# The small constant is added to the variance on VectorE; the Pool engine takes only the power

## The chip, the cores and the metric

The kernel runs on one core of one Trainium2 chip. The metric is device time in microseconds (us). Before the change the median of three runs is 1213.71 us, from 1210.83 to 1216.49. The profiled execution, from which every duration below comes, took 1214.21 us; its span from the first to the last instruction is 1212.4 us, so 1.8 us lie around the span.

In what follows PE is TensorE's matmul side and PEld its weight loads, DVE is VectorE, ACT is ScalarE, POOL or Pool is GpSimd, SP is SyncE (here only a DMA queue).

## The reference

Two decoder layers over 512 tokens of width 1024. Layer 0 mixes tokens by a gated MLP, layer 1 by sparse attention over a compressed key/value latent; behind each mixer come a layer norm, a mixture of 32 experts (two per token), a second layer norm and a gated addition. What the change touches is the norms:

```python
def _layer_norm(x, g, b, eps=1e-5):
    mu = jnp.mean(xf, axis=-1, keepdims=True)
    var = jnp.mean(jnp.square(xf - mu), axis=-1, keepdims=True)
    return ((xf - mu) * lax.rsqrt(var + eps)).astype(x.dtype) * g + b

def _rms_norm(x, g, eps=1e-6):
    ms = jnp.mean(jnp.square(xf), axis=-1, keepdims=True)
    return (xf * lax.rsqrt(ms + eps)).astype(x.dtype) * g

    v = _layer_norm(v, vn_g, vn_b)                    # layer 0, inside the mixer
    c_kv = _rms_norm(c_kv, kv_g)                      # layer 1, inside the mixer
        x = _layer_norm(ALPHA * x + mix, ln1_g[i], ln1_b[i])
        x = _layer_norm(ALPHA * x + ffn, ln2_g[i], ln2_b[i])
```

## The kernel before, in words

The 512 tokens lie in four tiles of 128, one token per partition, so every norm is done four times. There are five layer norms (the one in layer 0's mixer, and two per layer): 20 calls of `normalize`. The RMS norm of layer 1 is four more, written out in `attention_v`.

Each engine runs its own program in the order in which it is written; nothing reorders it. Engines wait for each other by semaphores: `then_inc` raises one when an instruction is done, `wait_ge` holds the engine's queue until a value is reached. `link` does both on one engine: it makes the next instruction of this engine wait for this one to be done.

`normalize` on DVE works as follows. Two `bn_stats` (L1480) and one `bn_aggr` (L1482) give mean and variance in `mv`, and `bn_aggr` raises `var_ready`. DVE then waits for its own `var_ready` and runs the centring (L1485): tile minus mean, times the gain, 128x1024. The Pool engine, woken by the same `var_ready`, meanwhile runs `rstd_of_tiles`: it adds the small constant (L565, one element per partition) and raises the sum to the power minus one half (L566, a two-input instruction with the tile `minus_half`), which raises `rstd_ready`. DVE waits for that and runs the scaling (L1487): tile times `rstd`, plus the bias, 128x1024. That raises `ln_done`.

Where the norms stand:

- Norm of V, in layer 0's mixer (`norm_v`): between the products of the input matrix; PE needs its results only behind all of these.
- First norm of a layer: in a loop over `step`. PE computes a tile's output product, DVE adds it to X (L1528) and normalizes; PE turns the tile (L1038) one step later and computes the router's product (L1049).
- Second norm of a layer: `combine(i)` adds a token's two expert rows (L1597, L1598) and normalizes. Behind it DVE goes on with the splitting of weights (L1475), the gate's bias (L1619) and the splitting of turned tiles (L1469); Pool multiplies and adds the gated part (L689, L691) between its norm steps.
- RMS norm: ACT squares the latent with a running sum (L774), which raises `var_ready`; Pool scales and adds (L581) and takes the power (L582); DVE scales the router weights of the indexer (L1302) and the latent (L1303).

Of the kernel before, what the change touches and what calls it, by code (L numbers as in the profile page):

```python
# [12 lines left out]
ALU = mybir.AluOpType  # L13
ACT = mybir.ActivationFunctionType
AX = mybir.AxisListType

P = 128
# [110 lines left out]
def trunk(nc, x, p, a_w_in, a_b_in, a_vn_g, a_vn_b, a_w_s, a_b_s, a_w_out,  # L128
# [54 lines left out]
    with ctx:  # L183
        def sb(name, shape, dt=F32):
            return ctx.enter_context(nc.sbuf_tensor(name, shape, dt))
# [126 lines left out]
        WI = sb("WI", [P, NT, IH])  # L312
        bn = sb("bn", [P, 2, 6])
        mv = sb("mv", [P, 2])
        rstd = sb("rstd", [P, 1])
        minus_half = sb("minus_half", [P, 1])
        m8 = sb("m8", [P, 8])
        ss = sb("ss", [P, NT])
# [26 lines left out]
        rr_full = [sem(f"rr_full{i}") for i in range(NT)]  # L345
        rr_used, x_scaled = sem("rr_used"), sem("x_scaled")
        g_sig, ple_done = sem("g_sig"), sem("ple_done")
        var_ready, rstd_ready, rl_used, sel_mask = (sem(n) for n in ("var_ready", "rstd_ready", "rl_used", "sel_mask"))
        lg_ps, lg_read, lg_max, p_exp, p_norm = (sem(n) for n in ("lg_ps", "lg_read", "lg_max", "p_exp", "p_norm"))
        out_done = sem("out_done")  # L350
# [181 lines left out]
        def _(pool):  # L532
# [27 lines left out]
            def rstd_of_tiles(n):  # L560

                for _ in range(n):
                    rstds[0] += 1
                    pool.wait_ge(var_ready, rstds[0])
                    link(g.tensor_scalar(rstd[:], mv[:, 1:2], LN_EPS, None, ALU.add))  # L565
                    g.tensor_tensor(rstd[:], rstd[:], minus_half[:], ALU.pow).then_inc(rstd_ready, 1)  # L566

            drained(pool, jobs["ws", 1])
            g.affine_select(out=WCT, in_=WCT, compare_op=ALU.is_ge, fill=0.0, base=0,
# [5 lines left out]
            for l in range(DEPTH):  # L575
                if l == 1:

                    for i in range(NT):
                        rstds[0] += 1
                        pool.wait_ge(var_ready, rstds[0])  # L580
                        link(g.tensor_scalar(ss[:, i:i + 1], ss[:, i:i + 1], 1.0 / LAT, RMS_EPS, ALU.mult, ALU.add))  # L581
                        g.tensor_tensor(ss[:, i:i + 1], ss[:, i:i + 1], minus_half[:], ALU.pow).then_inc(rstd_ready, 1)  # L582

                    g.memset(SEL[0], 0.0).then_inc(chain_p, 1)
                    links[0] += 1
                    pool.wait_ge(chain_p, links[0])
                    g.affine_select(out=SEL[0], in_=SEL[0], compare_op=ALU.is_ge, fill=-BIG, base=0,
                                    pattern=[[-1, P]], channel_multiplier=1).then_inc(sel_mask, 1)
                    for qt in range(1, NT):
                        pool.wait_ge(rl_used, IH * qt)  # L590
                        own = SEL[qt][:, qt * P:]
                        g.affine_select(out=own, in_=own, compare_op=ALU.is_ge, fill=-BIG, base=0,
                                        pattern=[[-1, P]], channel_multiplier=1).then_inc(sel_mask, 1)
# [104 lines left out]
        def _(act):  # L698
# [67 lines left out]
            for l in range(DEPTH):  # L766
                if l == 1:
                    act.dma_start(KVG, b_kv_g[0].partition_broadcast(P)).then_inc(kvg_loaded, 16)
                    weights_high("b", 1, 1)
                    copy_job(KIT, "ki")  # L770
                    for i in range(NT):
                        job = jobs["ck", i]
                        src = take(job)
                        s.activation(JUNK[:, i, :], src[:, IH:IH + LAT], ACT.Square, accum_out=ss[:, i:i + 1]).then_inc(var_ready, 1)  # L774
                    weights_high("b", 1, 2)
                    weights_high("b", 1, 3, range(PARTS // 2))
                    for b in range(4):
                        copy_job(QIT[:, b, :], "qi", b)
                    n = 0
                    for qt in range(1, NT):  # L780
                        for h in range(IH):
                            nk = (qt + 1) * P
                            src = take(jobs["ix", qt, h])
                            if n >= 2:
                                act.wait_ge(rl_used, n - 1)
                            s.activation(RL[:, n % 2, 0:nk], src[:, 0:nk], ACT.Relu).then_inc(job_a, 1)
                            n += 1
                    weights_high("b", 1, 3, range(PARTS // 2, PARTS))
                    for cc in range(2):
                        copy_job(CKT[:, cc, :], "ct", cc)  # L790
                    for h in range(HEADS):
                        copy_job(AT[:, h, :], "q", h, scale=float(HD) ** -0.5)
                    for h in range(HEADS):
                        copy_job(KT[:, h, :], "k", h)
                    act.wait_ge(rl_used, n)
                    for kt in range(NT):
                        for hg in range(2):
                            copy_job(VR[:, kt, hg * BANK:(hg + 1) * BANK], "v", kt, hg)
                    for u, (qt, hg) in enumerate(UNITS):
                        nk = (qt + 1) * P  # L800
                        if u < PARTS:
                            weights_high("out", 1, 0, (u,))
                        for j in range(4):
                            act.wait_ge(lg_max, u + 1)
                            s.activation(PR[:, j, 0:nk], PR[:, j, 0:nk], ACT.Exp, bias=nmx[:, j:j + 1],  # L805
                                         accum_out=rs[:, j:j + 1]).then_inc(p_exp, 1)
                        for kt in range(1, qt + 1, 2):
                            copy_job(PT[:, kt, :], "tr", u, kt)
                        copy_job(AT[:, 4 * hg:4 * hg + 4, qt * P:(qt + 1) * P], "pv", u)
                    for i in range(NT):  # L810
                        high, values = row_halves("out", i)
                        act.wait_ge(job_a, jobs["pv", 2 * i + 1].nth)
                        s.activation(rounded(high), values, ACT.Copy).then_inc(rows_high, 1)
                        if i == 0:
                            weights_high("out", 1, 1)
# [479 lines left out]
        def attention_v(dve, v, link, take, weights_low):  # L1295
            weights_low("b", 1, 1)
            dve.wait_ge(kvg_loaded, 16)
            for i in range(NT):
                src = take("ck", i)
                norms[0] += 1  # L1300
                dve.wait_ge(rstd_ready, norms[0])
                v.tensor_scalar(WI[:, i, :], src[:, 0:IH], float(IH * ID) ** -0.5, None, ALU.mult)  # L1302
                v.scalar_tensor_tensor(CK[:, i, :], src[:, IH:IH + LAT], ss[:, i:i + 1], KVG, ALU.mult, ALU.mult).then_inc(job_v, 1)  # L1303
# [139 lines left out]
        def _(dve):  # L1443
# [33 lines left out]
            def normalize(t, gain, bias):  # L1477
# [1 line left out]
                for n in range(NB):  # L1479
                    last = v.bn_stats(bn[:, n, :], t[:, n * BANK:(n + 1) * BANK])  # L1480
                link(last)
                v.bn_aggr(mv[:], bn[:]).then_inc(var_ready, 1)  # L1482
                norms[0] += 1
                dve.wait_ge(var_ready, norms[0])
                link(v.scalar_tensor_tensor(t, t, mv[:, 0:1], gain, ALU.subtract, ALU.mult))  # L1485
                dve.wait_ge(rstd_ready, norms[0])
                v.scalar_tensor_tensor(t, t, rstd[:], bias, ALU.mult, ALU.add).then_inc(ln_done, 1)  # L1487
# [167 lines left out]
```

## Time and profile before

| | |
|---|---|
| median of three runs | 1213.71 us (1210.83 to 1216.49) |
| profiled execution | 1214.21 us, span 1212.4 us |
| mean granted clock of TensorE | 0.920 |
| DVE busy | 457.9 us, 38% of the span |
| Pool busy | 245.0 us, 20% of the span |
| Pool, adding the constant (L565) | 20 instructions, 26.3 us |
| Pool, the power (L566) | 20 instructions, 11.4 us |
| Pool, scale and add of the RMS norm (L581) | 4 instructions, 1.5 us |

Busy time says how long an engine worked, not whether anything waited for it. That is read from two views: the timeline of an engine, which gives each instruction's start and duration and, in square brackets, the idle time before it with the engine and line that ended it; and the chain of waits, which goes back from the last instruction of the program to whatever released each step. A step that is not in the chain can become shorter without moving the end.

### The profile page before, as it was taken

The page shows a single profiled execution, that of the slowest core. Times are in us where ns is not written, and L with a number is a line of the kernel's source. Part 1 is how long each engine was busy: PE and PEld are TensorE (multiplying, and loading weights), DVE is VectorE, ACT ScalarE, POOL GpSimd, SP SyncE. Part 2 cuts the span into 40 slices and gives each one's busy share as a digit, 9 for nine tenths or more (in the row PEclk, how much of TensorE's full clock was granted, in tenths as well). Part 3 has the DMA queues.
Part 4 walks back from the last instruction along what each step waited for, and adds up shares of the span by engine and source line. Part 5 has one row for each costly group of instructions (what it writes and reads, how often), then busy time and mean ns, then how long its engine had stood idle before and what let it go on. Part 6 is the DMA issues. An engine that isn't in the chain of part 4 may idle for free.

```text
span 1212.4 us, 15083 instructions
## 1 busy us (share of the span) xinstructions
PE 1001.7 (83%) x5700; PEld 673.6 (56%) x5700; DVE 457.9 (38%) x835; ACT 318.5 (26%) x569; POOL 245.0 (20%) x356
## 2 busy tenths in 40 slices
PE   5999988888787886597999868798798878789288
PEld 4886874544443443476867455686454444345176
DVE  3348645120101011864399645445321111101484
ACT  3432213222112122323351433412221212112221
POOL 0002112232222211162100000012132222221135
PEclk9999997899989898698999979897899999999789
DMA  9524127999999996336212200006699999999601
GB/s 337 172 78 165 53 114 286 334 387 383 401 389 402 402 396 231 137 123 218 71 69 72 102 1 1 35 35 248 224 389 382 395 404 391 398 388 380 245 3 67
DMA packets 63743, 282.18 MB, mean 233 GB/s; under 512 B 17105, under 2 KB 20305, under 8 KB 47313
## 3 DMA queue, kind: packets, MB, share of 16 engines
q1 hardware_dynamic: 42752, 245.41, 52.5%
q0 software_dynamic: 11392, 21.00, 5.3%
q10 hardware_dynamic: 9552, 15.14, 3.4%
q8 instruction: 30, 0.49, 0.2%
q14 instruction: 17, 0.13, 0.0%
HBM read 275.23 MB, written 23.07 MB: 246 GB/s over the span
## 4 chain that ended last, share of the span: by engine, by line
PE 54%; DMA 28%; DVE 7%; issue 5%; ACT 4%; POOL 1%; SPq 1%; POOLq 0%; DVEq 0%
DMA wa<-in_e_w_in 26%; PE ps L1174 9%; PE ps L1063 9%; PE ps L1065 9%; PE ps L1064 9%; PE ps L1188 4%; PE ps L1038 2%; PE ps L1012 2%; PE ps L1166 2%; ACT C L805 1%; PE ps L1049 1%; PE ps L955 1%; PE ps L980 1%; PE ps L972 1%; PE ps L1158 1%
## 5 line engine op out<-in xcount | busy, mean ns | idle before, releaser
L1174 PE MATMUL ps<-wa,XT 128*64 128x256 f32 x1984 | 253.0, 413 | 78.9 <-DMA wa<-in_e_w_in 76.6
L1174 PEld LDWEIGHTS ps<-wa,XT 128*64 128x64 f32 x1984 | 155.6, 149 | 197.4 <-issue 145.9
L1548 DVE TENSOR_TENSOR XT<-XT,ps 128x128 f32<-128x128 f32 x64 | 18.4, 288 | 394.0 <-ACT XT L850 394.0
L1188 PE MATMUL ps<-wb,XT 128*64 128x512 f32 x496 | 119.7, 605 | 0.0
L565 POOL TENSOR_SCALAR rstd<-mv 128x1 f32<-128x1 f32 x20 | 26.3, 1313 | 396.8 <-DVE mv L1482 396.8
L846 ACT ACTIVATE XT<-ps 128x256 f32<-128x256 f32 x64 | 24.5, 383 | 294.5 <-PE ps L1174 294.5
L1038 PE MATMUL ps<-ident,X 128*128 128x128 f32 x192 | 32.6, 329 | 68.4 <-issue 42.3
L1065 PE MATMUL ps<-wb_r,XT_r 128*128 128x512 f32 x192 | 75.7, 394 | 0.0
L1551 DVE COPY B<-ps 64x512 f32<-64x512 f32 x64 | 44.4, 694 | 76.7 <-PE ps L1188 76.7
L1038 PEld LDWEIGHTS ps<-ident,X 128*128 128x128 f32 x192 | 27.6, 170 | 74.5 <-issue 54.3
L1063 PE MATMUL ps<-wb_r,C_r 128*128 128x512 f32 x152 | 60.7, 399 | 7.4 <-DVE XT_r L1469 3.8
L610 POOL DMA_INDIRECT y_rows<-B,sts x60 | 56.2, 937 | 49.5 <-POOL sts L641 48.3
L605 POOL DMA_INDIRECT B<-x_rows,stg x56 | 53.5, 956 | 45.9 <-POOL stg L629 43.3
L856 ACT ACTIVATE B<-ps 64x512 f32<-64x512 f32 x64 | 37.6, 588 | 95.5 <-PE ps L1188 95.5
L1166 PEld LDWEIGHTS ps<-ident,B 64*128 64x128 f32 x512 | 37.3, 141 | 37.7 <-issue 37.7
L1166 PE MATMUL ps<-ident,B 64*128 64x64 f32 x512 | 46.1, 231 | 12.3 <-DMA B<-x_rows,idx_tok 12.3
L1188 PEld LDWEIGHTS ps<-wb,XT 128*64 128x64 f32 x496 | 30.2, 136 | 46.7 <-issue 46.7
L1064 PE MATMUL ps<-wa_r,B_r 128*128 128x512 f32 x128 | 52.3, 408 | 0.0
L1064 PE MATMUL ps<-wa_r,C_r 128*128 128x512 f32 x128 | 50.5, 395 | 0.0
L1064 PE MATMUL ps<-wa_r,XT_r 128*128 128x512 f32 x128 | 50.4, 393 | 0.0
L1475 DVE TENSOR_TENSOR wa_r<-wa,wb_r 128x1024 fp32r<-128x1024 f32 x40 | 47.6, 1217 | 2.4 <-ACT wb_r L744 2.4
L629 POOL COPY stg<-idx_tok 64x1 uint32 (+1 forms) x56 | 10.0, 178 | 190.2 <-PE ps L1166 190.2
(233 smaller groups left out, 1706.4 us busy)
## 6 DMA issues: line engine op xcount, KB each, us to landing
wa<-in_e_w_in SPq DMA_DIRECT2D x62, 2048.0 KB, 27.0
wb<-in_e_w_out SPq DMA_DIRECT2D x62, 1024.0 KB, 21.8
wa<-y_rows ACTq DMA_DIRECT2D x8, 1024.0 KB, 8.2
wa<-in_a_w_in SPq DMA_DIRECT2D x3, 2048.0 KB, 13.7
wa<-in_b_w_in SPq DMA_DIRECT2D x3, 2048.0 KB, 8.5
wa<-in_a_w_out SPq DMA_DIRECT2D x2, 2048.0 KB, 7.7
x_rows<-C ACTq DMA_DIRECT2D x8, 512.0 KB, 2.7
A<-in_e_w_in SPq DMA_DIRECT2D x2, 2048.0 KB, 9.2
```

The lines of the kernel that those rows point to most:

```text
L605: pool.indirect_dma_start(XG[s], None, x_rows, bass.IndirectOffsetOnAxis(ap=col, axis=0), bounds_check=last_tok, oob_is_err=False).then_in ...
L610: pool.indirect_dma_start(y_rows, bass.IndirectOffsetOnAxis(ap=col, axis=0), src, None, bounds_check=last_row, oob_is_err=False).then_inc( ...
L856: s.activation(YO[slot][:, 0:BANK], ps[0:BLK, 4 + 2 * k, :], ACT.Copy).then_inc(yo_a[l], 1)
L1038: last = nc.tensor.transpose(ps[:, 2 * (n % 2) + h, b * P:(b + 1) * P], src[:, k * P:(k + 1) * P], ident[:])
L1063: mm(bank, left_high, right_high, start=(k == 0), stop=False)
L1064: mm(bank, left_high, right_low, start=False, stop=False)
L1065: last = mm(bank, left_low, right_high, start=False, stop=(k == KD - 1))
L1166: last = nc.tensor.transpose(ps[:, k, b * BLK:(b + 1) * BLK], XG[slot][:, b * P:(b + 1) * P], ident[0:BLK, 0:BLK])
L1174: last = mm(ps[n * BLK:(n + 1) * BLK, 2 + k, 0:FF], XGT[k][:, c, :], tile[:, c, n * FF:(n + 1) * FF], start=(c == 0), stop=(c == KD - 1))
L1188: last = mm(ps[n * BLK:(n + 1) * BLK, 4 + 2 * k + n, :], HT[k][:, c, :], tile[:, c, n * BANK:(n + 1) * BANK], start=(c == 0), stop=(c == 1))
L1475: v.tensor_tensor(rounded(values), values, rounded(high), ALU.subtract).then_inc(wgt_low, 1)
L1551: return v.tensor_copy(YO[slot][:, BANK:], ps[BLK:2 * BLK, 5 + 2 * k, :])
```

## The change

On DVE, `bn_aggr` is now linked and followed by an addition of the constant into a new tile `var`, which raises `var_ready`; the centring has no wait of its own any more. On Pool, the addition is gone and the power reads `var`. For the RMS norm, ACT's square raises a new semaphore `sq_ready`, DVE waits for it, scales and adds and raises `var_ready`; on Pool only the power is left.

```diff
@@ Pool, layer norm
                     pool.wait_ge(var_ready, rstds[0])
-                    link(g.tensor_scalar(rstd[:], mv[:, 1:2], LN_EPS, None, ALU.add))
-                    g.tensor_tensor(rstd[:], rstd[:], minus_half[:], ALU.pow).then_inc(rstd_ready, 1)
+                    g.tensor_tensor(rstd[:], var[:], minus_half[:], ALU.pow).then_inc(rstd_ready, 1)
@@ Pool, RMS norm
                         pool.wait_ge(var_ready, rstds[0])
-                        link(g.tensor_scalar(ss[:, i:i + 1], ss[:, i:i + 1], 1.0 / LAT, RMS_EPS, ALU.mult, ALU.add))
                         g.tensor_tensor(ss[:, i:i + 1], ss[:, i:i + 1], minus_half[:], ALU.pow).then_inc(rstd_ready, 1)
@@ ACT, RMS norm
-                        s.activation(JUNK[:, i, :], src[:, IH:IH + LAT], ACT.Square, accum_out=ss[:, i:i + 1]).then_inc(var_ready, 1)
+                        s.activation(JUNK[:, i, :], src[:, IH:IH + LAT], ACT.Square, accum_out=ss[:, i:i + 1]).then_inc(sq_ready, 1)
@@ DVE, RMS norm
                 src = take("ck", i)
+                dve.wait_ge(sq_ready, i + 1)
+                v.tensor_scalar(ss[:, i:i + 1], ss[:, i:i + 1], 1.0 / LAT, RMS_EPS, ALU.mult, ALU.add).then_inc(var_ready, 1)
                 norms[0] += 1
                 dve.wait_ge(rstd_ready, norms[0])
@@ DVE, normalize
                 link(last)
-                v.bn_aggr(mv[:], bn[:]).then_inc(var_ready, 1)
+                link(v.bn_aggr(mv[:], bn[:]))
+                v.tensor_scalar(var[:], mv[:, 1:2], LN_EPS, None, ALU.add).then_inc(var_ready, 1)
                 norms[0] += 1
-                dve.wait_ge(var_ready, norms[0])
                 link(v.scalar_tensor_tensor(t, t, mv[:, 0:1], gain, ALU.subtract, ALU.mult))
                 dve.wait_ge(rstd_ready, norms[0])
```

In the program's order the change looks as follows. First DVE in the first norm of V, before the change (A is the tile, LNG and LNB its gain and bias; the brackets hold the semaphores an instruction waits for):

```order
L1480 BN_STATS bn<-A 128x6 [waits z_done]
L1480 BN_STATS bn<-A 128x6
L1482 BN_AGGR mv<-bn 128x2 [waits chain_v]
L1485 SCALAR_TENSOR_TENSOR A<-A,mv,LNG 128x1024 [waits var_ready]
L1487 SCALAR_TENSOR_TENSOR A<-A,rstd,LNB 128x1024 [waits rstd_ready,chain_v]
```

and the same place after it:

```order
L1481 BN_STATS bn<-A 128x6 [waits z_done]
L1481 BN_STATS bn<-A 128x6
L1483 BN_AGGR mv<-bn 128x2 [waits chain_v]
L1484 TENSOR_SCALAR var<-mv 128x1 [waits chain_v]
L1486 SCALAR_TENSOR_TENSOR A<-A,mv,LNG 128x1024
L1488 SCALAR_TENSOR_TENSOR A<-A,rstd,LNB 128x1024 [waits rstd_ready,chain_v]
```

One small instruction stands between the aggregation and the centring; the centring follows it without a wait. On Pool, the end of the first norm's four steps and the loads behind them, before:

```order
L569 AFFINE_SELECT C<-C 128x1024 [waits chain_p,job_a]
L565 TENSOR_SCALAR rstd<-mv 128x1 [waits var_ready]
L566 TENSOR_TENSOR rstd<-rstd,minus_half 128x1 [waits chain_p]
...
L558 DMA LNG<-in_ln_g 128x1024 [waits ln_done]
L558 DMA LNB<-in_ln_b 128x1024
```

and after:

```order
L569 AFFINE_SELECT C<-C 128x1024 [waits chain_p,job_a]
L566 TENSOR_TENSOR rstd<-var,minus_half 128x1 [waits var_ready] x4
L559 DMA LNG<-in_ln_g 128x1024 [waits ln_done]
L559 DMA LNB<-in_ln_b 128x1024
L566 TENSOR_TENSOR rstd<-var,minus_half 128x1 [waits var_ready] x4
```

The power now waits for `var_ready` itself; the two loads of the next gain and bias keep their place. Last, DVE at the RMS norm of the first tile, before (CK is the latent, WI the indexer's weights):

```order
L1475 TENSOR_TENSOR wa_r<-wa,A_r 128x1024 [waits wgt_high] x4
L1302 TENSOR_SCALAR WI<-ps 128x8 [waits rstd_ready,job_done,kvg_loaded]
L1303 SCALAR_TENSOR_TENSOR C<-ps,ss,C 128x256
L1302 TENSOR_SCALAR WI<-ps 128x8 [waits rstd_ready,job_done]
L1303 SCALAR_TENSOR_TENSOR C<-ps,ss,C 128x256
```

and after:

```order
L1476 TENSOR_TENSOR wa_r<-wa,A_r 128x1024 [waits wgt_high] x4
L1300 TENSOR_SCALAR ss<-ss 128x1 [waits sq_ready,job_done,kvg_loaded]
L1303 TENSOR_SCALAR WI<-ps 128x8 [waits rstd_ready]
L1304 SCALAR_TENSOR_TENSOR C<-ps,ss,C 128x256
L1300 TENSOR_SCALAR ss<-ss 128x1 [waits sq_ready,job_done]
```

Here the small instruction stands behind the four splittings of weights, where DVE before only waited.

## Rows read from the trace of the kernel before

**Rows 1.** The page: the chain that ended last, its shares of the span by engine.

```profile
PE 54%; DMA 28%; DVE 7%; issue 5%; ACT 4%; POOL 1%; SPq 1%; POOLq 0%; DVEq 0%
```

**Rows 2.** DVE's timeline, a first norm: start us, duration us, line, operation, [idle before].

```profile
136.93 0.21 DVE L1482 BATCH_NORM_AGGREGATE mv<-bn 128x2 f32<-128x12 f32 x1
137.18 1.28 DVE L1485 SCALAR_TENSOR_TENSOR X<-X,mv,LNG 128x1024 f32<-128x1024 f32 x1
139.31 1.28 DVE L1487 SCALAR_TENSOR_TENSOR X<-X,rstd,LNB 128x1024 f32<-128x1024 f32 x1 [0.85 <-POOL rstd L566]
```

**Rows 3.** Pool's timeline in the same norm.

```profile
137.24 1.31 POOL L565 TENSOR_SCALAR rstd<-mv 128x1 f32<-128x1 f32 x1 [26.61 <-DVE mv L1482]
138.63 0.57 POOL L566 TENSOR_TENSOR rstd<-rstd,minus_half 128x1 f32<-128x1 f32 x1
```

**Rows 4.** Single lines of Pool: count, ns min/median/max, first and last start.

```profile
L565 POOL TENSOR_SCALAR rstd<-mv x20: 1310/1312/1319, 81.5 to 1185.3; 128x1 f32<-128x1 f32 x20
...
L581 POOL TENSOR_SCALAR ss<-ss x4: 190/190/931, 575.2 to 583.7; 128x1 f32<-128x1 f32 x4
```

**Rows 5.** Timelines of DVE and Pool, first tile of the RMS norm.

```profile
571.41 4.63 DVE L1475 TENSOR_TENSOR wa_r<-wa,A_r 128x1024 fp32r<-128x1024 f32 x4 [7.48 <-ACT A_r L744]
...
575.16 0.93 POOL L581 TENSOR_SCALAR ss<-ss 128x1 f32<-128x1 f32 x1 [14.67 <-ACT B L774]
```

**Rows 6.** Timelines of DVE and Pool, third tile of layer 0's second norm.

```profile
520.17 2.22 DVE L1487 SCALAR_TENSOR_TENSOR X<-X,rstd,LNB 128x1024 f32<-128x1024 f32 x1 [0.83 <-POOL rstd L566]
...
520.04 1.27 POOL L689 TENSOR_TENSOR B<-B,C 128x512 f32<-128x512 f32 x1
521.39 2.14 POOL L691 TENSOR_TENSOR X<-X,B 128x512 f32<-128x512 f32 x1
...
525.09 1.28 POOL L691 TENSOR_TENSOR X<-X,B 128x512 f32<-128x512 f32 x1
```

**Rows 7.** Two small instructions on DVE's timeline, without a wait between them.

```profile
187.96 0.17 DVE L1372 TENSOR_TENSOR XT<-C,XT 128x16 f32<-128x16 f32 x1
188.05 0.17 DVE L1373 TENSOR_SCALAR XT<-XT 128x16 f32<-128x16 f32 x1
```

**Rows 8.** The chain, first norms: start us, us, what.

```profile
139.31 1.30 DVE X L1487
140.66 1.09 PE ps L1038 x8
...
154.50 0.87 PE ps L1038 x8
...
178.92 1.30 DVE X L1487
```

**Rows 9.** DVE's timeline: layer 0's first norm, second tile; layer 1's second norm, first tile.

```profile
151.68 1.29 DVE L1487 SCALAR_TENSOR_TENSOR X<-X,rstd,LNB 128x1024 f32<-128x1024 f32 x1 [0.84 <-POOL rstd L566]
...
1149.77 1.28 DVE L1487 SCALAR_TENSOR_TENSOR X<-X,rstd,LNB 128x1024 f32<-128x1024 f32 x1 [0.85 <-POOL rstd L566]
```

**Rows 10.** The chain, the second norms of layers 0 and 1.

```profile
506.95 1.28 DVE X L1487
...
520.17 2.23 DVE X L1487
...
537.01 0.87 PE ps L1038 x8
...
1151.15 1.96 PE ps L1038 x8
...
1175.38 0.24 PE ps L1065
...
1177.02 0.69 DVE B L1619
```

**Rows 11.** The chain's shares by line, 60 to 110 and 575 to 604 us.

```profile
by line: PE ps L1064 33.6%; PE ps L1065 33.5%; PE ps L1063 33.1%
...
by line: PE ps L1065 33.9%; PE ps L1063 33.6%; PE ps L1064 33.4%
```

More of the change, by code:

```diff
@@ L314, in trunk @@
         mv = sb("mv", [P, 2])
-        rstd = sb("rstd", [P, 1])
+        var, rstd = sb("var", [P, 1]), sb("rstd", [P, 1])
         minus_half = sb("minus_half", [P, 1])
@@ L347, in trunk @@
         g_sig, ple_done = sem("g_sig"), sem("ple_done")
+        sq_ready = sem("sq_ready")
         var_ready, rstd_ready, rl_used, sel_mask = (sem(n) for n in ("var_ready", "rstd_ready", "rl_used", "sel_mask"))
```

## The prediction

> **What bounds the kernel now.** I read the chain of waits first. By engine it is PE and weight transfers; DVE has 7% of it, Pool 1% [rows 1]. The Pool instruction that goes has 26.3 us of busy time, so most of that time can't be on the path, and the question is what one norm loses by it and how many of the 24 norms the end waits for.
>
> Next the timelines of one norm. The aggregation ends at 137.14 (136.93 + 0.21), the centring runs from 137.18 to 138.46, the scaling starts at 139.31: DVE stands idle for 0.85 us [rows 2]. On Pool the addition runs from 137.24 to 138.55 and the power from 138.63 to 139.20; 0.11 us later DVE scales [rows 2, 3]. So the addition lies almost wholly beside the centring, which DVE must do anyway. Of its 1.31 us only the last 0.09 stick out behind the centring.
>
> Then the single lines. This addition of one element per partition takes 1310 to 1319 ns in all 20 norms, while the very similar one of the RMS norm takes 190 ns as the median of four calls and 931 in the longest [rows 4]. The long one started at 575.16, under DVE's splitting of weights, which has two SBUF operands as the centring has and ended at 576.04 (571.41 + 4.63); the addition ended at 576.09 [rows 5]. I read both as one thing: Pool's instruction is held until DVE's two-operand instruction is through, and then does its own work.
>
> How far behind, three rows tell. The addition of own time 0.19 ended 0.09 behind the centring [rows 2, 3] and 0.05 behind the splitting [rows 5]. Pool's X addition, 1.28 when undisturbed, took 2.14 under the scaling that ended at 522.39 (520.17 + 2.22): it ended at 523.53, 1.14 behind [rows 6]. A held Pool instruction thus ends its own time less 0.10 to 0.14 us behind the DVE instruction that holds it.
>
> **One layer norm, step by step.**
>
> The DVE addition. It is a 128x1 instruction; the nearest rows are 128x16 ones of 0.17 us, the second of which started 0.09 behind the first, without a wait between them [rows 7]. The centring has no wait in the new order, so the addition shifts it by 0.09; the link behind the aggregation costs the 0.04 that the centring's wait costs today (137.14 to 137.18) [rows 2]. Upper end: the centring starts only when the addition has ended and a wait is paid, 0.17 + 0.04 = 0.21. Lower end 0.08, the shortest step between two rows. I take 0.09.
>
> The Pool addition goes. The power becomes ready when the DVE addition ends, 0.17 behind its start, plus the 0.06 or more that Pool took to wake (137.24 against 137.18) [rows 2, 3]. The centring started 0.09 behind that start, some 0.14 before Pool is there. So the centring holds the power as it held the addition. Own time 0.57 [rows 3], less 0.12 (middle of 0.10 and 0.14): the power ends 0.45 behind the centring, the scaling starts 0.11 later. The idle time of 0.85 becomes 0.56. What is late next is the same power, now held in the addition's place. Bounds for its end: 0.43 behind the centring, and 0.65 (the whole 0.57 after a start 0.08 behind, the gap that rows 3 show between Pool's two instructions).
>
> The sum for one norm: 0.85 - 0.56 - 0.09 = 0.20 us gained. Best case 0.85 - 0.54 - 0.08 = 0.23 gained; worst case 0.85 - 0.76 - 0.21 = 0.12 lost.
>
> The rule that speaks against a larger gain is in the Trainium skill, page "SBUF — State Buffer", section "Who interferes with whom": a DVE instruction with two SBUF inputs contends with a GpSimd instruction that reads SBUF, the first to start keeps the shared pair for the whole instruction, and the other fully blocks. The trace agrees as far as the holding goes (1310 ns against 190). Taken by its word, "whole instruction", the power would start behind the centring's end and take its 0.57, and a norm would gain 0.85 - 0.68 - 0.09 = 0.08; the held rows, which end 0.10 to 0.14 earlier than that, decide for 0.20.
>
> A second rule of the Trainium skill stands on the page "VectorE: DVE Perf Modes", section "The DRAIN you can't avoid": the next operation starts only when the pipeline of the last is empty. By it the shift would be the 0.17 of the DVE addition and a norm would gain 0.12; the two rows that start 0.09 apart [rows 7] disagree, and I follow them.
>
> **How many norms count.** Norm of V, four: none; the chain from 60 to 110 us is matmuls alone [rows 11]. First norms, four per layer: the first and the last tile count, since PE turns the tile as soon as the scaling ends (139.31 + 1.30, then 140.66) [rows 8]; the second's scaling ends at 152.97, PE comes to it at 154.50 [rows 8, 9], and the third is placed alike. That is two per layer. Second norm of layer 0: the first three, the second and third of which are in the chain; the fourth ends before PE's turning at 537.01, which follows on matmuls [rows 10]. The first hides in a piece named "issue"; its counterpart in layer 1 ends at 1151.05 and PE starts at 1151.15 [rows 9, 10]. Second norm of layer 1: all four. In the middle the chain shows PE, but PE is through at 1175.62 and the next gate bias starts on DVE at 1177.02, behind its scaling [rows 10]; so DVE's own sequence from the first norm on sets that time, by 1.4 us, and the two inner norms (0.4 together) count in full. In all 2 + 3 + 2 + 4 = 11.
>
> RMS norm, four: none. From 575 to 604 us the chain is matmuls alone [rows 11]. The first DVE addition stands behind the four weight splittings to 576.04, as Pool's held one practically did [rows 5]; what is queued behind the new wait is L1302, which already waited for Pool. At a cost of at most 0.21 a tile, with PE not waiting, this is zero.
>
> What stays: where Pool has a gate product ready behind the power, that product starts before the scaling and holds it (2.22 instead of 1.28) [rows 6]. The power still precedes the scaling by 0.11 us and the gate product by less, so this 0.94 us remains in the norms that have it now.
>
> **Sum.** 11 x 0.20 = 2.2 us gained. The profiled execution took 1214.2, so 1212.0 is the forecast; that execution stood 0.5 above the median of the runs shown, 1213.7. With the bounds of a norm: 11 x 0.23 = 2.5 gained to 11 x 0.12 = 1.3 lost, 1211.7 to 1215.5.
>
> **Rivals.**
>
> *The power isn't held.* It would be done under the centring, and the scaling would follow with a gap of 0.04: a norm gains 0.85 - 0.04 - 0.09 = 0.72, eleven gain 7.9, and the time is 1206.3. For it: an addition and a power need not read alike. Against it: all 20 additions were held, and every instruction of Pool's that met a two-operand DVE instruction in these rows ended behind it.
>
> *Slower: two instructions in a row where one was hidden.* Place: between aggregation and scaling. The new addition delays the centring by its full 0.21, and the power, the long one of the two, shows its whole 0.57 plus 0.08 behind it. It decides where shift and new idle time together exceed 0.85; with 0.21 + 0.76 the eleven norms lose 1.3 us, 1215.5. For it: the hidden part of the pair goes and the visible part stays. Against it: the held rows and the 0.09 step.
>
> *The gain doesn't arrive.* PE or the weight stream takes up the slack: the nine norms besides V's that are off the path (five layer norms, four RMS) show how close PE's time lies, and the expert stage ends on weight transfers. Then about 1214.
>
> Pool coming first is no rival of its own: the centring would wait instead for the power's 0.45 or so, and the scaling follow at once, which makes the same sum.
>
> **How the numbers follow.** Forecast 0.70, not arriving 0.12, slower 0.10, not held 0.08. One run scatters by nearly 3 us to either side of the median (1210.8 to 1216.5), so half of that for a median of runs goes on each end of 1211.7 to 1215.5; the lower end is drawn out further towards 1206.3: 1208.5 to 1216.8. About 0.5%, 6.1 us, is what a measurement of this kernel can tell from no change: below 1207.6 lies nearly all of the case "not held" and a trace of scatter, 0.09; above 1219.8 nothing but scatter on the slower case, 0.03; the rest is 0.88.
>
> **What would show it.** Right: a power of about 1.6 us, from 0.14 behind the centring's start to 0.45 behind its end (1.28 - 0.14 + 0.45); an idle time of 0.5 to 0.6 before the scaling; a centring that starts 0.13 (0.04 + 0.09) behind the aggregation's end. Wrong: a power of 0.57 under the centring with no idle time before the scaling (then the time is that of the first rival); a centring that starts 0.2 or more behind the aggregation; a gate product that now meets other scalings; a norm of the inner tiles in the chain.

## The result, and the profile after

The changed kernel takes 1207.91 us (median of 22 runs, 1206.31 to 1212.04), the kernel before beside it 1211.48 us (22 runs, 1205.85 to 1216.49). The ratio is 0.9969 with a 95% interval of 0.9958 to 0.9981: faster by 3.6 us by the medians and 3.8 by the ratio, within 2.3 to 5.1. That is less than the 0.5% that the prediction took as the least that can be told from no change; with 22 runs of each kernel the interval still leaves no change out. The forecast was 1212.0 us and a gain of 2.2; the measured time lies 0.6 us below the low end of the range, 1208.5.

The profiled execution of the changed kernel took 1209.16 us, its span is 1207.0 us against 1212.4. Its lines stand a number off those of the kernel before (L1484 is the new addition, L1486 the centring, L1488 the scaling, L566 the power).

First one norm, the first tile of layer 0's first norm: DVE's and Pool's timelines of the changed kernel (start us, duration us, line, operation, [idle time before it and what ended it]). They answer to [rows 2, 3].

```profile
137.12 0.21 DVE L1483 BATCH_NORM_AGGREGATE mv<-bn 128x2 f32<-128x12 f32 x1
137.37 0.15 DVE L1484 TENSOR_SCALAR var<-mv 128x1 f32<-128x1 f32 x1
137.44 1.27 DVE L1486 SCALAR_TENSOR_TENSOR X<-X,mv,LNG 128x1024 f32<-128x1024 f32 x1
139.24 1.28 DVE L1488 SCALAR_TENSOR_TENSOR X<-X,rstd,LNB 128x1024 f32<-128x1024 f32 x1 [0.53 <-POOL rstd L566]
...
137.60 1.52 POOL L566 TENSOR_TENSOR rstd<-var,minus_half 128x1 f32<-128x1 f32 x1 [27.61 <-DVE var L1484]
```

The power, 0.57 us before, now takes 1.52 because it lies under the centring. It ends at 139.12, 0.41 behind the centring's end (137.44 + 1.27). From the aggregation's end to the scaling's start it is 1.91 us (137.33 to 139.24); it was 2.17 (137.14 to 139.31). So a norm gains 0.26 us. All 20 norms are alike in this, as the single lines of Pool and DVE show (count, ns min/median/max):

```profile
L566 POOL TENSOR_TENSOR rstd<-var,minus_half x20: 1518/1522/1537, 81.8 to 1180.3; 128x1 f32<-128x1 f32 x20
...
L1484 DVE TENSOR_SCALAR var<-mv x20: 152/153/155, 81.6 to 1180.1; 128x1 f32<-128x1 f32 x20
...
  POOL rstd L566: 10.4, 20
```

The last of these rows is DVE's idle time before the scaling, over all 20 norms: 10.4 us, 0.52 each, where it was 16.9 us, 0.83 to 0.85 each. The chain of the changed kernel by engine is much as it was [rows 1]:

```profile
PE 56%; DMA 27%; DVE 7%; issue 5%; ACT 4%; POOL 1%; SPq 1%; POOLq 0%; DVEq 0%
```

Then a difference that no norm explains. In layer 0's second norm PE pauses until the third tile is normalized, then turns it and goes on with the gate's products. PE's timeline at that place, first of the kernel before, then of the changed one:

```profile
522.45 1.68 PE L1038 MATMUL ps<-ident,X 128*128 128x128 f32 x8 [1.85 <-DVE X L1487]
523.77 0.78 PE L1063 MATMUL ps<-wb_r,B_r 128*128 128x512 f32 x1
524.35 0.63 PE L1064 MATMUL ps<-wa_r,B_r 128*128 128x512 f32 x1
```

```profile
519.32 1.09 PE L1037 MATMUL ps<-ident,X 128*128 128x128 f32 x8 [1.05 <-DVE X L1488]
520.16 0.47 PE L1062 MATMUL ps<-wb_r,B_r 128*128 128x512 f32 x1
520.48 0.39 PE L1063 MATMUL ps<-wa_r,B_r 128*128 128x512 f32 x1
```

Before, the eight turnings take 1.68 us and a product 0.63; after, 1.09 and 0.39. The stretch from 519 to 527 us says why: its columns are length, busy time (and count) of PE, PEld, DVE, ACT and POOL, the granted clock, the DMA share and GB/s; the kernel before, then the changed one.

```profile
519.00:527.00 8.00, 6.15 (x25) 4.92 (x24) 5.54 (x6) 2.16 (x3) 6.92 (x6) 0.79 0.01 2
```

```profile
519.00:527.00 8.00, 7.68 (x42) 6.61 (x43) 6.32 (x8) 2.14 (x3) 3.99 (x3) 1.00 0.02 3
```

Before, TensorE ran part of this stretch at its lower level, 1.2 GHz (mean granted 0.79); after, all of it at 2.4 GHz. The chain gives what that costs; before the change ([rows 10] have the scaling just ahead of it), then after:

```profile
522.45 1.68 PE ps L1038 x8
...
530.66 0.87 PE ps L1038 x8
```

```profile
519.32 1.09 PE ps L1037 x8
...
525.90 0.88 PE ps L1037 x8
```

From this turning to the next it was 8.21 us and is 6.58: 1.6 us. PE's pause ahead of it shrank from 1.85 to 1.05 us. Of these 0.80 us the two norms between the first tile's turning and the third's make 0.49 (496.46 to 522.45 before, 493.82 to 519.32 after). The rest is PE's own stretch ahead of the pause, which scatters: in a second profile of the changed kernel the pause was 1.51 us.

So the theory after the first look had two parts. Theory H: the power is held by the centring, a norm gains 0.26 us, and 11 norms count, 2.9 us in all. Rival C: part of the gain comes from the clock, which no longer falls at the third tile. Rival R: the RMS part brings something, since between the attention's first and last units the first pair of profiles differs too.

### The profile page after: what moved, and what is told of

The parts are those of the page before. It is cut to its first block, busy times and chain, and to the rows that moved or that the text cites. A ratio compares the mean times of both kernels' runs of the same rounds, so it can differ in the third digit from the quotient of the medians.

```text
span 1207.0 us, 15083 instructions
## 1 busy us (share of the span) xinstructions
PE 998.2 (83%) x5700; PEld 671.3 (56%) x5700; DVE 460.2 (38%) x859; ACT 318.4 (26%) x569; POOL 237.0 (20%) x332
## 4 chain that ended last, share of the span: by engine, by line
PE 56%; DMA 27%; DVE 7%; issue 5%; ACT 4%; POOL 1%; SPq 1%; POOLq 0%; DVEq 0%
DMA wa<-in_e_w_in 25%; PE ps L1173 10%; PE ps L1062 9%; PE ps L1064 9%; PE ps L1063 9%; PE ps L1187 5%; PE ps L1037 2%; PE ps L1011 2%; PE ps L1165 2%; ACT C L804 1%; PE ps L1048 1%; PE ps L954 1%; PE ps L979 1%; PE ps L971 1%; PE ps L1003 1%
## 5 line engine op out<-in xcount | busy, mean ns | idle before, releaser
L566 POOL TENSOR_TENSOR rstd<-var,minus_half 128x1 f32<-128x1 f32 x20 | 30.5, 1523 | 401.1 <-DVE var L1484 401.1
L1165 PE MATMUL ps<-ident,B 64*128 64x64 f32 x512 | 46.1, 232 | 12.6 <-DMA B<-x_rows,idx_tok 12.6
```

Of the source, the lines that this page charges most:

```text
L1165: last = nc.tensor.transpose(ps[:, k, b * BLK:(b + 1) * BLK], XG[slot][:, b * P:(b + 1) * P], ident[0:BLK, 0:BLK])
```

## The experiments

Differences against the changed kernel are judged by the ratios, all of which are against the kernel before, measured beside it.

**The kernel before, against itself.** No edit.

> The kernel before, run once more against itself. Every theory: ratio 1.000 within 0.0015. Theory H (the power is held by the centring, 0.26 us gained in each of 11 norms, 2.9 us in all; what the two first profiles differ by beyond that is scatter): per norm the idle time before the scaling is again 0.84 and the held addition 1.31; whether TensorE's clock drops at the third tile of layer 0's second norm may differ from the first profile. Rival C (the clock: in the changed kernel TensorE's shorter pause there keeps the clock at its upper level, which gave 1.6 us in the first pair of profiles): TensorE again pauses 1.8 us or more before turning the third tile, and the turning and the next six products run at the lower level again, some 8.2 us from that turning to the next against 6.6 in the changed kernel.

1211.86 us, ratio 0.9993 (0.9976 to 1.0011). The clock fell again at the same place; PE's timeline of this run:

```profile
522.61 1.82 PE L1038 MATMUL ps<-ident,X 128*128 128x128 f32 x8 [1.91 <-DVE X L1487]
```

The comparison shows nothing where nothing is changed, and the fallen clock was no accident of the first profile.

**Layer norms alone.** The RMS norm's lines put back as they were before.

> Only the 20 layer norms as in the changed kernel, the RMS norm as before. Theory H: all of the gain, ratio 0.9976 (2.9 us) from the norms alone. Rival C: the clock's 1.6 us on top, 0.9963. Rival R (the RMS part gives what the layer norms don't: between 605 and 775 us the changed kernel's profile gained 1.6 us): the gain is smaller than the changed kernel's 0.9969 by 1.6 us, about 0.9982.

1207.04 us, ratio 0.9965 (0.9949 to 0.9981): the whole gain. The point lies at rival C's 0.9963; the interval reaches to H's 0.9976. The pause before the third tile was 1.06 us and the clock stayed up.

**The RMS norm alone.** The layer norms' lines put back.

> Only the RMS norm as in the changed kernel, the 20 layer norms as before. Theory H: 1.000, since TensorE's products cover these four norms. Rival R: 0.9987 (1.6 us). All: the power takes 0.55 us unheld in all four, and the idle time before the router-weight scaling falls or stays within 0.1 us.

1211.38 us, ratio 0.9999 (0.9981 to 1.0016): nothing. Rival R's 0.9987 isn't excluded by this interval alone, but with the layer norms alone giving all, little is left for it. The trace shows nothing either: from the turning ahead of the attention's mixer to layer 1's first norm it was 235.4 to 237.1 us in four profiles with the old RMS norm and 235.4 to 238.1 in three with the new one, as the scatter has it. Under the old norms the clock now fell in layer 1 instead: there PE paused 1.92 us and its eight turnings took 1.91; in layer 0 it paused 2.12 and the clock held. PE's timeline:

```profile
520.62 1.09 PE L1038 MATMUL ps<-ident,X 128*128 128x128 f32 x8 [2.12 <-DVE X L1489]
...
1175.64 1.91 PE L1038 MATMUL ps<-ident,X 128*128 128x128 f32 x8 [1.92 <-DVE X L1489]
```

So a longer pause doesn't bring the clock down each time; it may.

**One norm made longer.** In the third tile of layer 0's second norm five one-element additions stand ahead of the aggregation:

```diff
                 link(last)
+                if norms[0] == 10:
+                    for _ in range(5):
+                        link(v.tensor_scalar(pad[:], bn[:, 0, 0:1], LN_EPS, None, ALU.add))
                 link(v.bn_aggr(mv[:], bn[:]))
```

> The changed kernel with five linked one-element additions (0.93 us together) in one norm, the third tile of layer 0's second norm. Theory H: 0.93 us more than the changed kernel. With the clock: TensorE's pause before that tile's turning grows from 1.05 to about 2.0 us, and the clock drops as in two of three profiles of kernels with the old norm: turning to turning 8.2 instead of 6.6 us, 2.5 us more than the changed kernel in such an execution.

1209.56 us, ratio 0.9988 (0.9974 to 1.0002). The changed kernel in the same session stood at 1208.20 and 0.9966, so 0.93 us of work cost 2.7 us by the ratios and 1.4 by the medians; with intervals of some 1.7 us to either side the times don't tell 0.93 from 2.5. The profile does. PE's timeline and the stretch in this run:

```profile
519.41 1.66 PE L1038 MATMUL ps<-ident,X 128*128 128x128 f32 x8 [2.05 <-DVE X L1492]
```

```profile
519.00:527.00 8.00, 7.59 (x31) 6.41 (x31) 6.32 (x8) 2.15 (x3) 4.04 (x3) 0.79 0.01 2
```

The pause is 2.05 us, the clock falls to the 0.79 of the kernel before, and on this timeline the next turning starts at 527.45, 8.0 us later, as in the kernel before (522.45 to 530.50). This is the picture of the kernel before, brought back in the changed one by lengthening one pause. Adding 1.6 us for the clock to the 0.93 gives 2.5; from the first tile's turning to the fourth's this profile has 40.81 us against 38.25 in the changed kernel, 2.56 more.

**The pause filled.** In the kernel before, PE turns the identity twelve times while it waits for the third tile, into a bank that the real turning overwrites:

```diff
                 def normalized(i):
+                    if i == 2:
+                        n = TR[name, i]
+                        pe.wait_ge(tr_a, n - 1)
+                        pe.wait_ge(tr_v, n - 1)
+                        for b in range(12):
+                            nc.tensor.transpose(ps[:, 2 * (n % 2), (b % 4) * P:(b % 4 + 1) * P], ident[:], ident[:])
                     pe.wait_ge(ln_done, LN[l, 2] + i + 1)
```

> The kernel before, with twelve turnings of the identity on TensorE (some 1.3 us, written to a bank that the real turning overwrites) in the pause ahead of the third tile of both layers' second norms. Rival C (the clock's drop there is part of the gain): TensorE's clock stays at its upper level from 519 to 527 us and from 1172 to 1180 us, turning to turning takes 6.6 us in layer 0, and the time falls by up to 1.6 us, ratio 0.9987 or a little above, with less scatter. Theory H alone: the norms take what they took, ratio 1.000.

1210.79 us, ratio 0.9988 (0.9974 to 1.0003): the point that rival C gave, in an interval that just reaches no change (by the medians it is 0.7 us). The profile is plainer: the pause is 0.56 us, the clock is 1.00 in both stretches, and from the first tile's turning to the fourth's it takes 38.74 us in place of 40.39. PE's timeline, then the stretch in layer 0:

```profile
521.75 1.09 PE L1038 MATMUL ps<-ident,X 128*128 128x128 f32 x8 [0.56 <-DVE X L1493]
```

```profile
519.00:527.00 8.00, 7.44 (x43) 6.25 (x42) 5.89 (x6) 2.14 (x3) 6.33 (x5) 1.00 0.00 0
```

**All norms made longer.** The five additions in all 20 layer norms.

> The changed kernel with five linked additions of one element per partition (0.15 to 0.19 us each, 0.95 in all) in front of the aggregation in all 20 layer norms. Theory H (11 norms count): 11 x 0.95 = 10.4 us more than the changed kernel, and where the longer pauses let TensorE's clock drop at the third tile of the second norms up to 1.6 us more per layer: ratio 1.0055 to 1.008 against the kernel before. If all 20 counted: 19 us more, 1.012. If only the 7 that the chain of waits names counted: 6.7 us, 1.0025.

1221.48 us, ratio 1.0073 (1.0046 to 1.0100), 12.6 us above the changed kernel. The additions took 0.91 us and one more gap, 0.93 in all; eleven norms make 10.2, and the clock fell in this profile in both layers (pauses of 2.80 and 2.58 us). With up to 1.6 for each of the two the sum is 10.2 to 13.4. Twenty norms would have made 18.6, which the interval of some 3 us to either side excludes; seven would have made 6.5, or 9.7 with the clock, which it barely leaves open. The run's time alone can't fix the count at eleven, since the nine other norms, lengthened here too, cost some 3 us in the next run. The table at the end of this section, read from the profiles, settles it for ten of the eleven.

**The other nine made longer.** The same additions only where the prediction counted nothing.

> The same five additions only in the nine layer norms that the prediction held to be off the path (norm of V, the two inner tiles of the first norms, the last tile of layer 0's second norm). Theory H: nothing, ratio 0.997 as the changed kernel. If each counted: 8.6 us more, 1.004.

1210.64 us, ratio 0.9994 (0.9978 to 1.0010): some 3 us above the changed kernel, not nothing. Two places show where the 0.93 us used up the cover: behind the norm of V, where DVE now runs straight into the eight gate steps, and at the last tile of layer 0's second norm, for which PE now waits 0.26 us. The chain at the first:

```profile
110.38 0.60 DVE B L1510
110.98 1.13 DVE wa_r L1477
112.11 0.55 DVE B L1510
112.66 1.11 issue
```

and PE's timeline at the second place:

```profile
535.47 1.09 PE L1038 MATMUL ps<-ident,X 128*128 128x128 f32 x8 [0.26 <-DVE X L1492]
```

In the changed kernel DVE still had 0.88 us of idle time before its last bias at 110.93; four norms longer by 0.93 ate that. The turning of the first norm's first tile came 0.6 us later than in the changed kernel (141.16 against 140.58), but it came at 141.11 with the layer norms alone, so that this size lies in the scatter. The inner tiles of the first norms cost nothing: 39.31 us from the first tile's turning to the last's in both layers, as in the changed kernel. In layer 0's second norm the same measure grew by 0.76 us, about half of it at the fourth tile; the other half is 0.89 us of idle time ahead of the second tile's scaling, where the other norms have 0.51 to 0.53, and its cause is open. Most of the rest of this profile's difference lies in layer 0's stage of the experts, which no norm touches: from the chain's gather to its last scatter 269.7 us against 268.0 in the changed kernel's first profile; over the profiles of this study it ranged from 266.9 to 269.8, with the high end in the changed kernel's second profile. So for a gain of 0.26 a norm these nine are off the path, as counted; for a loss of 0.93 they aren't all.

**The power ahead of the centring.** The centring waits for the power, so that nothing on DVE runs beside it.

```diff
-                link(v.scalar_tensor_tensor(t, t, mv[:, 0:1], gain, ALU.subtract, ALU.mult))
                 dve.wait_ge(rstd_ready, norms[0])
+                link(v.scalar_tensor_tensor(t, t, mv[:, 0:1], gain, ALU.subtract, ALU.mult))
```

> The changed kernel, but the centring waits for the power, so that no DVE instruction runs beside it. Theory H: the power takes 0.57 us, not 1.52; from the aggregation's end to the scaling 0.04 + 0.15 + 0.07 + 0.57 + 0.12 + 1.28 + 0.04 = 2.27 us against 1.91 in the changed kernel, so 0.36 x 11 = 4.0 us slower than it, ratio 1.000 against the kernel before. If the power's 1.52 us were its own time with the new operand, it stays at 1.5 and the norms take 3.2 us each: 14 us slower, 1.009.

1215.66 us, ratio 1.0034 (1.0015 to 1.0053). The power took 547 to 567 ns in all 20 norms, so the 1.52 us was the hold and not its own time. A norm took 2.18 us from the aggregation to the scaling (137.61 to 139.79):

```profile
138.47 1.28 DVE L1487 SCALAR_TENSOR_TENSOR X<-X,mv,LNG 128x1024 f32<-128x1024 f32 x1 [0.68 <-POOL rstd L566]
139.79 1.28 DVE L1488 SCALAR_TENSOR_TENSOR X<-X,rstd,LNB 128x1024 f32<-128x1024 f32 x1
...
137.88 0.55 POOL L566 TENSOR_TENSOR rstd<-var,minus_half 128x1 f32<-128x1 f32 x1 [26.81 <-DVE var L1484]
...
1173.13 2.30 DVE L1487 SCALAR_TENSOR_TENSOR X<-X,mv,LNG 128x1024 f32<-128x1024 f32 x1 [0.66 <-POOL rstd L566]
```

That is 0.27 more than in the changed kernel, 3.0 us over eleven norms. The loss was 8.2 us, twice what was expected: the last row shows a centring of 2.30 us. Pool's gate product, ready behind the power, now starts just ahead of the centring (1173.07, 1.29 us) and holds it; Pool's addition behind it holds the scaling (2.17 us), which the product held before. With three such norms on the path that adds 3.1 us, and the clock fell in both layers, which costs 1.6 us in layer 0.

**The centring cut in two.** Two instructions of 512 columns:

```diff
-                link(v.scalar_tensor_tensor(t, t, mv[:, 0:1], gain, ALU.subtract, ALU.mult))
+                for n in range(NB):
+                    h = slice(n * BANK, (n + 1) * BANK)
+                    last = v.scalar_tensor_tensor(t[:, h], t[:, h], mv[:, 0:1], gain[:, h], ALU.subtract, ALU.mult)
+                link(last)
```

> The changed kernel with the centring cut into two instructions of 512 columns. If the hold lasts only while DVE's two-operand instruction runs and Pool then gets its turn between the two halves: the power ends under the second half or shortly behind it, its duration falls from 1.52 to about 1.0, the idle time before the scaling falls from 0.53 to 0.1 or less, the second half starts late by Pool's reading; if that reading is short (0.1 us), 0.3 to 0.4 us more gained per norm, 11 norms, ratio 0.993 to 0.994 against the kernel before; if Pool keeps the pair for its whole own time of 0.42 to 0.57, no more than the changed kernel, 0.996 to 0.998. If Pool gets no turn between two instructions that DVE issues back to back: the power stays at 1.5, the idle time at 0.53, ratio 0.997 to 0.998.

1205.42 us, ratio 0.9946 (0.9924 to 0.9967), the first of the three ways in which it could go, with the point a little above its 0.993 to 0.994. DVE's and Pool's timelines in the same norm as above:

```profile
137.25 0.21 DVE L1483 BATCH_NORM_AGGREGATE mv<-bn 128x2 f32<-128x12 f32 x1
...
137.56 1.41 DVE L1488 SCALAR_TENSOR_TENSOR X<-X,mv,LNG 128x512 f32<-128x512 f32 x2
139.01 1.28 DVE L1491 SCALAR_TENSOR_TENSOR X<-X,rstd,LNB 128x1024 f32<-128x1024 f32 x1
...
137.73 0.99 POOL L566 TENSOR_TENSOR rstd<-var,minus_half 128x1 f32<-128x1 f32 x1 [28.66 <-DVE var L1484]
```

Pool gets its turn between the halves: the power takes 0.99 us and ends at 138.72, under the second half. The two halves take 1.41 us together, 0.13 more than one piece, and the scaling follows without idle time: 1.55 us from aggregation to scaling, against 1.91 and 2.17. Eleven norms would make 4.0 us against the changed kernel; the ratios differ by some 2.5 us, with intervals that overlap. PE's waits ahead of the third tiles are down to 0.20 us in layer 1 and none in layer 0, so that from there on PE's own products set the time.

**Cut at a quarter.** 256 and 768 columns in place of 512 and 512.

> The changed kernel with the centring cut at 256 columns instead of 512. Theory H: Pool takes its turn after 0.39 us instead of 0.69; the power ends earlier under the second part, and the scaling follows the centring without idle time as with the even cut; same time as the even cut, ratio 0.994 to 0.996. If Pool's turn comes too late for the shorter first part (it wakes 0.16 us behind the centring's start), the second part holds it: the power takes 1.5 us again and the idle time is back at 0.5, ratio 0.997 to 0.998.

1205.90 us, ratio 0.9945 (0.9925 to 0.9966), as the even cut. The power took 720 to 737 ns, and again no scaling waited: between these two places of the cut there is no difference in time.

**The cut, and Pool's gate product behind the norm.**

```diff
                         rstd_of_tiles(1)
+                        pool.wait_ge(ln_done, LN[l, 2] + i + 3)
```

> The kernel with the cut centring; Pool's gate product besides waits until the norm in front of it has ended, so that it can't hold the scaling. Both theories: the scaling takes 1.28 us in all 20 norms instead of 2.19 in four of them. Three of the four lie on the path by the prediction's count: 0.9 x 3 = 2.7 us less than the cut centring alone, ratio 0.992. If Pool's later products become the bound (the gate's buffers come free 1.3 us later), no gain or a loss, 0.995 to 0.997.

1204.79 us, ratio 0.9941 (0.9918 to 0.9964). The scaling did take 1.28 us everywhere (at most 1287 ns). The expected 2.7 us didn't come, 0.6 did, which these intervals can't tell from none. Two things bear on it. The hold went elsewhere; on DVE's timeline it now stands, in layer 1, at the next tile's first expert row:

```profile
1169.03 2.05 DVE L1602 SCALAR_TENSOR_TENSOR X<-wa,gates,X 128x1024 f32<-128x1024 f32 x1
...
1175.51 1.28 DVE L1492 SCALAR_TENSOR_TENSOR X<-X,rstd,LNB 128x1024 f32<-128x1024 f32 x1
```

And with the cut alone PE hardly waits for these norms any more, as said above, so there was little left to gain: the count of three held norms on the path was the changed kernel's. PE's timeline has no wait ahead of the third and fourth tiles of layer 1 here:

```profile
1165.31 1.04 PE L1038 MATMUL ps<-ident,X 128*128 128x128 f32 x8
1177.08 1.03 PE L1038 MATMUL ps<-ident,X 128*128 128x128 f32 x8
```

**The changed kernel once more.** No edit.

> The changed kernel once more. Theory H with the clock as a second part (11 norms x 0.26 = 2.9 us, and up to 1.6 us where the old kernel's clock drops at the third tile): ratio 0.9965 to 0.9976; TensorE's pause before the third tile of the second norms is at most 1.4 us and its clock stays at the upper level in both layers. Theory H alone (the clock gives nothing in the mean): 0.9976.

1208.20 us, ratio 0.9966 (0.9951 to 0.9982), with pauses of 1.51 and 1.25 us before the third tiles and the clock at its upper level in both layers. The first of them is a little above the 1.4 that was expected.

**The count, read from the profiles.** PE turns a tile as soon as its norm is done, where it waits for it. From the start of the first tile's turning to that of the fourth's lie the norms of the second to the fourth tile, and these stretches repeat within 0.03 us where the clock does the same. The last one, of the kernel before and of the changed kernel, on PE's timelines:

```profile
1151.15 1.94 PE L1038 MATMUL ps<-ident,X 128*128 128x128 f32 x8 [20.90 <-issue]
...
1189.66 1.09 PE L1038 MATMUL ps<-ident,X 128*128 128x128 f32 x8 [0.51 <-DVE X L1487]
```

```profile
1146.48 1.94 PE L1037 MATMUL ps<-ident,X 128*128 128x128 f32 x8 [20.93 <-issue]
...
1184.21 1.09 PE L1037 MATMUL ps<-ident,X 128*128 128x128 f32 x8 [0.24 <-DVE X L1488]
```

| us from first to fourth turning | layer 0, first norm | layer 1, first norm | layer 0, second norm | layer 1, second norm |
|---|---|---|---|---|
| before | 39.60 | 39.61 | 40.39 (clock fell) | 38.51 |
| before, again | 39.58 | 39.59 | 40.39 (clock fell) | 38.50 |
| RMS norm alone | 39.58 | 39.61 | 38.73 | 39.49 (clock fell) |
| pause filled | 39.57 | 39.58 | 38.74 | 38.48 |
| changed | 39.31 | 39.31 | 38.25 | 37.73 |
| changed, again | 39.34 | 39.34 | 38.23 | 37.74 |
| layer norms alone | 39.33 | 39.33 | 38.23 | 37.72 |
| all norms longer | 40.26 | 40.27 | 41.69 (clock fell) | 40.80 (clock fell) |

Without the clock the norms gain 0.26, 0.26, 0.5 and 0.77 us here: one, one, two and three norms of 0.26, as the prediction counted them. With 0.93 us more in every norm the first two stretches grow by some 0.94 each: the inner tiles don't count there even then. The four first tiles lie ahead of these stretches. In the first norms PE's wait for them fell from 0.36 or 0.37 us to none that the timeline shows, in layer 0's second norm from 21.4 to 21.6 us to 21.1 or 21.2. In layer 1's second norm it didn't fall (20.90 to 20.98 before, 20.86 to 21.10 after), though it grew to 21.86 with the longer norms. So ten of the eleven are seen in the gain and the eleventh only in the loss. The clock's fall costs 1.66 us in layer 0 and 1.0 in layer 1.

## Why the prediction was right or wrong

**The base of the sum: wrong, the step that failed.** The sum says that the profiled execution took 1214.2 us and sets the forecast and the range against it. Over 22 runs the kernel before has a median of 1211.5; the three runs that were shown had 1213.7. From the right base the forecast would have been 1209.3. So 2.7 of the 4.1 us by which 1212.0 missed lie in the base and not in the change; 0.7 lie in the size of a norm's gain, and 0.7 are left for the clock and for scatter. The text took half of the runs' scatter as the error of a median; with three runs it was 2.2 us, nearly the whole of what one run strays. That three runs stood so high was bad luck; to start from one execution that stood higher still was a choice. By the time alone the rival "not held" with its 1206.3 us comes closer than the forecast, and only the traces decide against it.

**The hold: right.** The power was held in the addition's place, as [rows 4 to 6] let one foresee: 1.52 us of it against the 1.6 named as the sign, and 0.55 when nothing runs beside it. The first rival, a power that isn't held, is out. The rule of the Trainium skill, page "SBUF — State Buffer", section "Who interferes with whom", that the one who starts first keeps the shared pair for the whole instruction and the other fully blocks, agrees with the trace in kind: the power ended behind the centring in all 20 norms. In size it ended 0.41 us behind and not its whole own time of 0.55. Cutting the centring let Pool in between, which fits a hold that lasts one instruction.

**One norm: the term was too small.** 0.26 us gained, 0.20 forecast. The shift by the DVE addition was 0.07 (137.37 to 137.44) for 0.09, not the addition's whole 0.15; the power's end behind the centring 0.41 for 0.45; the centring itself 1.276 for 1.284 us. Each error is small, and they happen to go the same way: 11 x 0.06 makes 0.7 us.

**The count: right for a gain of this size, but for one norm that isn't seen.** PE's stretches show seven norms of the eleven and its waits three of the four first tiles. Delays in the nine others cost about a third of 9 x 0.93 in time; of that the profile shows 0.4 us at the fourth tile of layer 0's second norm, where the cover was overrun, and much of the rest is the expert stage's scatter.

**The RMS norm: right.** Nothing from it. DVE's idle time in a tile is divided now between the wait for the square and the wait for the power, which takes 0.55 us unheld.

**What was missing: the clock.** No step of the prediction asked what a shorter norm does to PE's pause. With the old norms and the pause left as it was the clock fell in each of three profiles, in one layer or the other; with the new norms alone it fell in none of three. Where it falls it costs 1.66 us in layer 0 and 1.0 in layer 1. The norms' 2.6 to 2.9 us (ten or eleven of them) and a share of the clock's make up the 3.8 to 4.2 us that the three comparisons gave (0.9969, 0.9965, 0.9966). How large the share is in the median of many runs isn't settled: filling the pause gave 1.4 us with an interval from 3.1 us down to a loss of 0.4, and runs without a profile don't show where the clock fell.

**Slower, or not arriving:** neither came about. The gain arrived, and the weight stream of the expert stage only added scatter.

## What to carry to other kernels

A small instruction of Pool that is held beside a DVE instruction with two SBUF operands looks long but costs little; what counts is how much of its own time remains behind the DVE instruction, and taking one of two such instructions away saves little more than its visible end (0.26 us of 1.31 here). Where Pool's result is needed right behind a long DVE instruction, cut that instruction once: the 0.53 us of waiting here became 0.13 us of a longer centring. And set a forecast against the median of all runs there are, not against the one execution that was profiled, and give a median of three nearly the scatter of a single run.

## What the runs showed of the hardware

- Pool gets in between two DVE instructions that are issued back to back with no wait between them; its one-element power delays the second by 0.13 us at most (1.41 us for the halves together).
- A held Pool instruction ends 0.41 us (power, own time 0.55) behind the instruction that holds it: some 0.14 us of its own time is saved.
- Beside a DVE instruction with one operand in PSUM Pool isn't held. In the kernel before, its X addition took 1.29 us, its undisturbed time, though it started under such an instruction:

```profile
537.12 1.23 DVE L1469 TENSOR_TENSOR XT_r<-ps,wb_r 128x1024 fp32r<-128x1024 f32 x1 [1.61 <-ACT wb_r L732]
...
537.62 1.29 POOL L691 TENSOR_TENSOR X<-X,B 128x512 f32<-128x512 f32 x1
```

- TensorE's granted clock fell from 2.4 to 1.2 GHz behind pauses of 1.85 to 3.14 us before the third tile, in eight of eleven cases, and behind none of 1.74 us or less; the same pause of some 1.9 us did both. A pause is thus a condition here and not the whole cause. In layer 0 the fall cost 1.6 us each time: in the kernel before, the eight turnings took 1.68 us for 1.09 and the next five products 0.43 for 0.23. In layer 1 it cost 1.0 us or less.
